# The current block's scores of attention units 2 and 3 in the HGRN bank, with new orders on ScalarE and VectorE, in a two-layer hybrid trunk

## The edit

The program order of TensorE stays as it is; what it waits for changes. The scores of units 2 and 3 against their own block go to `pc` instead of `pb`. `pc` must then be free of the last key-value product (a wait on `s_Ab` and `s_Sa`), and the next tile's HGRN scores wait for the last exponential of it. ScalarE takes the exponential of unit 1's own block and the state's decay ahead of the copy of the values and the tanh of the queries; the exponential of unit 2 against the block before and the square of the second half's HGRN outputs come ahead of the exponentials of the second half's cumulated decays; the exponential of unit 2's own block comes ahead of the square of x and the second tanh. VectorE does the first attention output ahead of the second scan. The four loads of mask constants count on a semaphore of their own, for which only their readers wait. Each cast of second-layer weights is cut in two halves at two places of the step.

```diff
@@ -164,6 +164,7 @@
 
         s_const0 = sem("const0")
         s_const = sem("const")
+        s_mask = sem("mask")
         s_gpost = sem("gpost")
 
         s_wg = [[sem("wg%d_%d" % (l, j)) for j in range(len(GROUPS))] for l in range(NL)]
@@ -245,8 +246,8 @@
         s_yn = sem("yn")
         s_yx = sem("yx")
 
-        n_const0, n_const = 2, 9
-        N_RECAST = len(GROUPS) + 4
+        n_const0, n_const, n_mask = 2, 5, 4
+        N_RECAST = 2 * (len(GROUPS) + 4)
 
         def steps():
 
@@ -303,8 +304,8 @@
                 load_x(1)
                 for i in range(2):
                     other = slice(64 - 64 * i, 128 - 64 * i)
-                    sp.dma_start(out=qa[:, i, :, other], in_=c_neg.rearrange("p (a r) -> p a r", a=8)).then_inc(s_const, 16)
-                    sp.dma_start(out=kTm[other, i].rearrange("p b h t -> p (b h t)"), in_=c_hide).then_inc(s_const, 16)
+                    sp.dma_start(out=qa[:, i, :, other], in_=c_neg.rearrange("p (a r) -> p a r", a=8)).then_inc(s_mask, 16)
+                    sp.dma_start(out=kTm[other, i].rearrange("p b h t -> p (b h t)"), in_=c_hide).then_inc(s_mask, 16)
                 for n, c, d in steps():
                     edge = n == NT - 1
                     if edge:
@@ -327,7 +328,7 @@
                         sp.wait_ge(s_q2, 3 * (n + 1))
                         after(sp, s_scc, 4 * n)
                         if n == 0:
-                            sp.wait_ge(s_const, 16 * n_const)
+                            sp.wait_ge(s_mask, 16 * n_mask)
                         sp.dma_start_transpose(out=qaT[:], in_=qa[:].rearrange("p g j r -> p (g j r)")).then_inc(s_qaT, 16)
                         after(sp, s_kT, 32 * n)
                         sp.dma_start_transpose(out=kS[:], in_=ka[:]).then_inc(s_kS, 16)
@@ -426,26 +427,40 @@
                                         start=True, stop=True)
                     ins.then_inc(s_K, 1)
 
-                def att_scores(u, block):
+                def att_scores(u, block, bank):
 
                     gg, jh = divmod(u, 2)
                     for h in range(2):
                         qs = slice(h * 64, (h + 1) * 64)
-                        ins = pe.matmul(pb[:].rearrange("p (a t) -> p a t", a=4)[:, :, qs], lhsT=kTm[:, gg, block, h, :],
+                        ins = pe.matmul(bank[:].rearrange("p (a t) -> p a t", a=4)[:, :, qs], lhsT=kTm[:, gg, block, h, :],
                                         rhs=qaT[:, 8 * gg + 4 * jh:8 * gg + 4 * jh + 4, qs], start=True, stop=True)
                     return ins
 
                 def att_prev(g, u):
+
                     if not first(g):
-                        after(pe, s_PTc, 4 * g + u)
-                        att_scores(u, 2 - 2 * (g % 2)).then_inc(s_scp, 1)
+                        k = with_prev(g) - 1
+                        if u < 3:
+                            after(pe, s_PTc, 4 * (g - 1) + 2 if u == 0 else 4 * g + u)
+                        after(pe, s_PTp, 4 * k + u)
+                        att_scores(u, 2 - 2 * (g % 2), pb).then_inc(s_scp, 1)
 
                 def att_cur(g, u):
-                    if first(g):
-                        after(pe, s_PTc, 4 * g + u)
+
+                    if u >= 2:
+                        if u == 2:
+                            pe.wait_ge(s_Ab, 2 * (g + 1))
+                            after(pe, s_Sa, 2 * with_next(g))
+                        else:
+                            pe.wait_ge(s_PTc, 4 * g + 3)
+                        att_scores(u, 1, pc).then_inc(s_scc, 1)
                     else:
-                        pe.wait_ge(s_PTp, 4 * (with_prev(g) - 1) + u + 1)
-                    att_scores(u, 1).then_inc(s_scc, 1)
+                        if first(g):
+                            after(pe, s_PTc, 4 * (g - 1) + 2 if u == 0 else 4 * g + 1)
+                            after(pe, s_PTp, 4 * with_prev(g - 1) if g > 0 else 0)
+                        else:
+                            pe.wait_ge(s_PTp, 4 * (with_prev(g) - 1) + u + 1)
+                        att_scores(u, 1, pb).then_inc(s_scc, 1)
 
                 def att_values(g, u):
                     gg = u // 2
@@ -481,12 +496,14 @@
                         proj_T(n, F_ + 1, P1, s_F)
                     if c == 0:
                         pe.wait_ge(s_const, 16 * n_const)
+                        pe.wait_ge(s_mask, 16 * n_mask)
                     if c is not None:
                         pe.wait_ge(s_kk, 2 * (c + 1))
                         pe.wait_ge(s_qq, 2 * c + 1)
                         if c > 0:
                             after(pe, s_Sa, 2 * with_next(c - 1))
                             pe.wait_ge(s_Ab, 2 * c)
+                            pe.wait_ge(s_PTc, 4 * c)
                         scores(c, 0)
                     if n is not None:
                         pe.wait_ge(s_tF, 2 * n + 1)
@@ -629,7 +646,7 @@
                 def exp_cur(g, u):
                     act.wait_ge(s_scc, 4 * g + u + 1)
                     after(act, s_pv, 4 * g + u - 1)
-                    act.activation(out=PTc[u % 2][:].rearrange("p a t -> p (a t)"), in_=pb[:], func=AF.Exp, scale=0.125).then_inc(s_PTc, 1)
+                    act.activation(out=PTc[u % 2][:].rearrange("p a t -> p (a t)"), in_=(pb, pc)[u // 2][:], func=AF.Exp, scale=0.125).then_inc(s_PTc, 1)
 
                 def square_o(g, h):
                     act.wait_ge(s_O, 2 * g + h + 1)
@@ -688,25 +705,25 @@
                         exp_bq(n, 0)
                     if c is not None:
                         exp_prev(c, 1)
+                        exp_cur(c, 1)
+                        if not last(c):
+                            decay(c)
                     if n is not None:
                         copy_va(n)
                         tanh_q(n, 0)
                     if c is not None:
-                        if not last(c):
-                            decay(c)
-                        exp_cur(c, 1)
                         exp_prev(c, 2)
+                        square_o(c, 1)
                     if n is not None:
                         exp_bk(n, 1)
                         exp_bq(n, 1)
                     if c is not None:
-                        square_o(c, 1)
+                        exp_cur(c, 2)
                     if n is not None:
                         if n + 1 < G:
                             square_x(n + 1)
                         tanh_q(n, 1)
                     if c is not None:
-                        exp_cur(c, 2)
                         if not last(c):
                             state_bf(c, 0)
                         exp_prev(c, 3)
@@ -919,11 +936,9 @@
                         out_hgrn(c, 0)
                         if not last(c):
                             state_add(c, 1)
+                        out_att(c, 0)
                     if n is not None:
                         scan(n, 1)
-                    if c is not None:
-                        out_att(c, 0)
-                    if n is not None:
                         silu_q(n, 0)
                         keys(n, 0)
                     if c is not None:
@@ -960,14 +975,19 @@
 
                 def recast(k):
 
+                    if not 0 <= k < N_RECAST:
+                        return
+                    k, half = divmod(k, 2)
+                    cc = slice(half * 4, half * 4 + 4)
                     if k < len(GROUPS):
                         c0, w = GROUPS[k]
-                        pool.dma_start(out=w1_in[:, 8 * OFF[k]:8 * (OFF[k] + w)].rearrange("p (c n) -> p c n", c=8),
-                                       in_=w_in[1].rearrange("(c p) n -> p c n", p=128)[:, :, c0:c0 + w]).then_inc(s_pre, 16)
+                        pool.dma_start(out=w1_in[:, 8 * OFF[k]:8 * (OFF[k] + w)].rearrange("p (c n) -> p c n", c=8)[:, cc],
+                                       in_=w_in[1].rearrange("(c p) n -> p c n", p=128)[:, cc, c0:c0 + w]).then_inc(s_pre, 16)
                     else:
                         h, q = divmod(k - len(GROUPS), 2)
-                        pool.dma_start(out=w1_out[:, h, q * 8:(q + 1) * 8],
-                                       in_=w_out[1].rearrange("(c p) n -> p c n", p=128)[:, q * 8:(q + 1) * 8, h * 512:(h + 1) * 512]).then_inc(s_pre, 16)
+                        cc = slice(q * 8 + half * 4, q * 8 + half * 4 + 4)
+                        pool.dma_start(out=w1_out[:, h, cc],
+                                       in_=w_out[1].rearrange("(c p) n -> p c n", p=128)[:, cc, h * 512:(h + 1) * 512]).then_inc(s_pre, 16)
 
                 def rstd(g, ss, r, n_el, s_in, s_mean, s_out, s_free):
                     pool.wait_ge(s_in, g + 1)
@@ -1054,6 +1074,7 @@
                         head_norm(c, 0)
                     if n is not None:
                         rotate(n, 2, kav, 2)
+                        recast(2 * (n - FIRST_RECAST))
                     if n == 0:
                         load_group(V_ + 1)
                         load_group(Z_)
@@ -1081,8 +1102,8 @@
```

(4 more changed lines are left out.)

## What the kernel has to compute

```python
def hybrid_layer(x, w_in, w_out, g_pre, g_post, lb, g_head, sinks):     # x: (16, 2048, 1024)
    h = rms_norm(x, g_pre)
    proj = einsum('bsd,de->bse', h, w_in)                               # 6400 columns
    q_h, f_h, i_h, z_h, q_a, k_a, v_a, z_a = split(proj)
    o_h = hgrn2(q_h, f_h, i_h, lb)          # 8 heads, S_t = diag(f_t) S_{t-1} + (1 - f_t) i_t^T, o_t = S_t^T q_t
    o_h = rms_norm(o_h, g_head) * silu(z_h)
    q_a, k_a = rotary(q_a), rotary(k_a)     # 16 query heads and 2 key heads of 64
    o_a = sliding_window_attention(q_a, k_a, v_a, sinks) * silu(z_a)    # window 128, softmax with a sink
    y = einsum('bse,ed->bsd', concat([o_h, o_a]), w_out)
    return x + rms_norm(y, g_post)
```

## Where the time went without the edit

| | before |
|---|---|
| time, median of 3 (lowest to highest) | 2434.0 us (2429.67 to 2438.82) |
| time of the profiled execution, span of its slowest core | 2438.34 us, 2436.8 us |
| TensorE matmul busy | 2240.6 us, 92% |
| VectorE busy | 1793.1 us, 74% |
| ScalarE busy | 1325.0 us, 54% |
| GpSimd busy | 1369.5 us, 56% |
| from 1800 to 2380 us: TensorE, VectorE busy | 560.32 us, 466.56 us of 580 |
| chain that ended last | PE 50%, DVE 22%, issue 14%, DMA 5%, ACT 5% |

### Profiler output for the unedited kernel

How to read it: one execution, slowest core, us unless ns; L and a number is a source line. 1 busy time by engine, 2 the same in 40 slices (tenths; PEclk the granted TensorE clock), 3 DMA queues, 4 the chain that set the end, 5 groups by cost and what they waited for, 6 DMA issues and landing times.

```text
span 2436.8 us, 67489 instructions; the slowest of 8 cores (2411.6 to 2436.8 us)
## 1 busy us (share of the span) xinstructions
PE 2240.6 (92%) x20320; PEld 1393.4 (57%) x20320; DVE 1793.1 (74%) x4664; ACT 1325.0 (54%) x2279; POOL 1369.5 (56%) x1497
## 2 busy tenths in 40 slices
PE   2479999989899999999999999999999999999996
PEld 1245566556565566656556656655655665566563
DVE  1167877777777877787778788778778877877873
ACT  1145565555555565565555556556555655655552
POOL 2145665655555655665555565566555556655652
PEclk8589999999999999999999999999999999999998
DMA  9955567677667655434496543543444344445432
GB/s 136 163 107 112 102 118 136 110 112 123 119 119 125 121 103 112 96 79 105 103 296 169 112 86 83 112 93 88 99 103 88 85 112 92 89 99 103 88 80 72
DMA packets 522530, 271.02 MB, mean 111 GB/s; under 512 B 460224, under 2 KB 495424, under 8 KB 520384
## 3 DMA queue, kind: packets, MB, share of 16 engines
q1 hardware_dynamic: 486848, 232.11, 44.4%
q0 software_dynamic: 35328, 34.61, 10.6%
HBM read 157.58 MB, written 50.86 MB: 86 GB/s over the span
## 4 chain that ended last, share of the span: by engine, by line
PE 50%; DVE 22%; issue 14%; DMA 5%; ACT 5%; SPq 2%; DVEq 1%; POOL 0%; ACTq 0%; POOLq 0%
PE P L394 26%; PE P L385 10%; PE P L469 9%; DVE lf L761 6%; DVE S L806 2%; DMA xk<-kkT 2%; DVE tR L847 2%; DVE tR L848 2%; DVE O_bf L819 2%; PE pb L434 2%; DMA Win<-w_in 2%; DVE O_bf L864 1%; DVE Mm L754 1%; ACT L594 1%; DVE tR L844 1%
## 5 line engine op out<-in xcount | busy, mean ns | idle before, releaser
L394 PE MATMUL P<-Win,xT 128*128 128x512 bf16 (+1 forms) x4608 | 1011.7, 372 | 41.0 <-DMA Win<-w_in 23.2
L394 PEld LDWEIGHTS P<-Win,xT 128*128 128x128 bf16 x4608 | 433.1, 99 | 489.5 <-issue 64.5
L385 PE MATMUL P<-xT,Win 128*128 128x128 bf16 x8192 | 496.7, 221 | 45.1 <-DVE xT L737 27.5
L385 PEld LDWEIGHTS P<-xT,Win 128*128 128x128 bf16 x8192 | 477.9, 99 | 63.4 <-issue 46.1
L469 PE MATMUL P<-Wout,OT 128*128 128x512 bf16 x2048 | 488.3, 382 | 5.1 <-DMA OT<-O_bf 5.0
L1005 POOL TENSOR_TENSOR qa<-tR 128x256 bf16<-128x256 f32 x128 | 94.1, 735 | 497.8 <-DVE tR L845 497.8
L469 PEld LDWEIGHTS P<-Wout,OT 128*128 128x128 bf16 x2048 | 192.6, 98 | 195.7 <-issue 11.9
L864 DVE SCALAR_TENSOR_TENSOR O_bf<-pms,rden,gate_a 128x64 bf16<-128x64 f32 x1024 | 219.9, 277 | 64.1 <-DVE rden L858 64.0
L1023 POOL TENSOR_TENSOR xr<-xr,tY 128x1024 f32<-128x1024 f32 x64 | 150.7, 2355 | 185.3 <-DVE tY L871 185.3
L632 ACT ACTIVATE PTc<-pb 128x512 bf16<-128x512 f32 x256 | 152.3, 595 | 181.2 <-PE pb L434 175.1
L627 ACT ACTIVATE PTp<-pb 128x512 bf16<-128x512 f32 x240 | 142.3, 593 | 166.9 <-PE pb L434 166.9
(11 more groups left out here) (82 smaller groups left out, 3649.2 us busy)
## 6 DMA issues: line engine op xcount, KB each, us to landing
xt<-x SPq DMA_DIRECT2D x64, 512.0 KB, 4.4
xr<-x SPq DMA_DIRECT2D x64, 512.0 KB, 3.5
x<-xr SPq DMA_DIRECT2D x32, 512.0 KB, 6.7
out<-xr SPq DMA_DIRECT2D x32, 512.0 KB, 3.0
Win<-w_in POOLq DMA_DIRECT2D x12, 1024.0 KB, 22.8
w_in<-w_in POOLq DMA_DIRECT2D x12, 1024.0 KB, 13.4
Win<-w_in SPq DMA_DIRECT2D x12, 1024.0 KB, 11.8
kTm<-kS SPq DMA_DIRECT2D x128, 64.0 KB, 2.2
```

What stands on the lines that cost most here:

```text
L385: ins = pe.matmul(bank[:, hh * 128:(hh + 1) * 128], lhsT=Wg[j][:, c, hh * 128:(hh + 1) * 128], rhs=xT[:, c, :], start=(c == 0), stop=(c == 7))
L394: ins = pe.matmul(bank[:, 0:w], lhsT=xT[:, c, :], rhs=Wg[j][:, c, :], start=(c == 0), stop=(c == 7))
```

## Timing with the edit

About level: a run takes 0.26% less time than it did.

The changed kernel took 2429.1 us (median of 22 runs, 2426.17 at the lowest) against 2435.8 us before (22 runs). The ratio is 0.9974 with a 95% interval of 0.9962 to 0.9986: faster by a quarter of a per cent, 6.7 us by the medians, where 44 us had been forecast. In the profiled execution the slowest core spans 2425.2 us (2436.8 before), but the mean of the eight cores is 2421.3 us against 2421.5: in these two executions the typical core takes as long as ever, and only the slowest one became shorter.

The account below looks back on a forecast made before the run. The prediction took TensorE, about 97% busy over most of the second layer, as the bound, so only its remaining waits could go: 32 + 11 + 6 - 5 = 44 us, giving 2390 us, range 2355 to 2420.

Parts of the forecast that it names:

- 43 us of waits: TensorE's waits counted as gain: 32 us for score exponentials and 11 us for the first attention outputs.
- The score waits of 36.9 us would go, 32 of them as time: TensorE's 57 waits for exponentials in the one score bank; earlier exponential and second bank to save 32 of 36.9 us.
- the first outputs ahead of the scan would bring 11 us: TensorE's 15.8 us waiting for first attention outputs to leave their bank; moved ahead of VectorE's scan, 11 us counted.
- 5 us taken off for waits that return: Second half's scan stands behind four output multiplies (1.1 us), so its exponentials, keys and queries come later: 5 us lost.
- The start brings 6 us: 14.7 us wait for a tanh behind mask constants; only 6 counted, as weights still to land cost another 23.2 us.
- The halved casts bring nothing: Second layer's weight casts, each cut in two halves: counted as no gain.
- The strongest way to end slower: VectorE cannot recover 1.1 us before TensorE needs next projections' banks: 70 us cost against 49 saved, 2455 us; slower 0.08.

## Review

### Why the prediction was wrong

**The main cause.** The prediction took 43 us of waits off TensorE, priced what would come back at 5 us, and forecast 2390 us; the kernel went from 2435.8 to 2429.1 us. TensorE's waits were removed where they had been, but a step is a loop through VectorE, which works without waiting for another engine from the rotary to the second silu of the queries, and that stretch was made longer. Medians over all cores and the plain steps (36 to 62), in us; the first three lines count from the start of VectorE's weighting of x:

```
                                              before    changed
start of the rotary                            12.89      13.27
end of the second silu of the queries          30.94      31.66
start of TensorE's value projection            31.55      31.80
VectorE's stretch, rotary to second silu       18.05      18.38
   of it the second scan                        1.22       1.55
from the silu to the value projection           0.61       0.14
TensorE from there to the next rotary          16.86      17.11
step                                           35.52      35.64
```

In the changed kernel the value projection starts 0.14 us after the silu, and on the slowest core it waits for VectorE in 60 of 64 steps. Before, it started 0.61 us after it, so only 0.61 - 0.14 = 0.47 us a step, 28 us over 60 steps, could have been gained with VectorE's stretch as it stood. Of that the longer scan took 0.33 us, and 0.245 us went to a new wait of TensorE's gate projection for the norm of y, VectorE's normalisation of the output projection, which now came later: -0.47 + 0.33 + 0.245 is about +0.1, and the step went from 35.52 to 35.64 us. By means over the same steps the gap behind the silu changed by -0.45 us, VectorE's stretch by +0.15 and TensorE's by +0.30, and the step is 35.68 us in both kernels.

The experiments bear this out with one reservation. With the square of x moved ahead of the late exponentials the wait for the norm went and the step fell by 0.24 us to 35.40: that term is shown. With the state's decay done in one multiply on GpSimd, which ends before the scan begins, the scan was back at 1.22 us and the step fell to 35.31 us, the time to 0.9898 of that before: the collision with the decay is shown to cost time. But there VectorE's stretch fell by 0.73 us, since a small copy behind the scan became shorter too, and the wait for the norm grew by 0.37 us; that the step fell by just the 0.33 us of the scan is luck, and no run takes the scan's 0.33 us away alone.

**Why the scan became longer.** The new order gives GpSimd the state's decay earlier and VectorE the scan later, so a decay is running when the scan begins: it has run for 0.57 us of its 1.04, and the scan takes 1.55 us in plain steps. In the cast steps, where the half cast put into the middle of GpSimd's queue (0.82 us) shifts the decay once more, the scan's median is 2.07 us (1.55 in steps 22 to 29 of the same layer, without casts), and these steps became 35.93 us where the kernel without the new orders, but with the same halved casts, has 35.53. Before, the two met as well, but the scan was ahead by 0.01 us (start us, duration us, what):

```profile
1799.90 1.21 DVE L761 TENSOR_TENSOR_SCAN lf<-m,lf 128x512 f32<-128x512 bf16 x1
1799.91 2.04 POOL L1016 TENSOR_TENSOR S<-S,ab 128x512 f32<-128x512 f32 x1 [1.52 <-ACT ab L614]
```

There the scan kept its 1.21 us, and the decay took 2.04 us in place of 1.04. In 40 of the 208 plain steps read before the change, a decay was ahead even then, so the 1.22 us rested on a margin of a hundredth of a microsecond, which the prediction did not look at. The Trainium skill, "SBUF — State Buffer", section "Who interferes with whom", states that a VectorE instruction with two SBUF inputs contends with a GpSimd instruction that reads SBUF, and that the order of issue decides which of them blocks. The trace agrees: the scan reads two SBUF tiles, and begun 0.04 us after a 1.04 us decay it took 2.08 us, 0.87 more than the 1.21 us that it took when it began first.

**Where the measured 6.7 us came from.** From the parts that the prediction had counted least. With the halved casts and the mask constants' own semaphore alone, and none of the orders or the bank, the ratio was 0.9958; with the whole change it was 0.9974. The two intervals of the ratio overlap, so the times alone do not show that the orders and the bank cost anything. The steps do: between steps 4 and 21 the mean core took 610.4 us before, 603.4 with those two parts alone and 611.2 with the whole change, so there the orders and the bank gave back 7.8 us; these are single executions, but the scan alone, 1.72 us in the mean cast step against 1.21, makes 0.51 us a step or some 8 us.

**The steps of the prediction, one by one.**

- *The score waits of 36.9 us would go, 32 of them as time, and the first outputs ahead of the scan would bring 11 us.* The score waits went: 3.8 us are left. But a wait taken away is time only if nothing else is due at the same moment. This is the first step that failed: the waits were summed on TensorE alone, and VectorE's stretch up to TensorE's next meeting with it was not laid beside them. 43 us were counted where the slack was 0.47 us a step, 28 us. The wait for outputs rose from 15.8 to 52.3 us, since TensorE now arrives early at the second output. The move of the first outputs was needed in the plain steps (with it undone a step took 36.38 us) but not in the cast steps (35.70 us against 35.93).
- *5 us taken off for waits that return.* This is the second step that failed, and the one that took the whole gain. In the plain steps the longer scan and the wait for the norm of y cost 0.33 + 0.245 us, 34 us over 60 steps, or 27 us by the means. In TensorE's list on the profiled cores, 36.5 us came back for outputs (52.3 - 15.8), and 11.5 us for the silu, which had been 0.4. With 28 us of slack, 3 us of the start and only the 5 us off, the time would have been about 2410 us, an estimate from these rows that lies inside the stated range.
- *The start brings 6 us.* About half: the third tile starts 3.3 us earlier in the mean (147.0 against 150.3), 4.6 us with the halved casts and the semaphore alone. The 14.7 us wait went, and TensorE's waits for weights, all in the first 130 us, grew from 23.2 to 34.8 us on the profiled cores, as the prediction had allowed for.
- *The halved casts bring nothing.* Wrong. Before, the slowest core waited 16.4 us for transposed keys, and the time is that of the slowest core; over the eight cores these waits were 7.7 us in the mean, and 1.6 to 2.6 us in each of the eight kernels with halved casts. With the halved casts and the semaphore alone the slowest core's stretch from step 4 to 21 went from 620.0 to 604.6 us. The two parts were not run apart, but the constants are loaded once, at the start.
- *The strongest way to end slower: VectorE cannot give back the 1.1 us of outputs put ahead of the scan.* It named the right engine and the right place, with the wrong price and reason. With the short instructions ahead of the four multiplies the outputs hold the scan back by about 1.5 us; the order of the two within VectorE's stretch does not change its length, the collision with GpSimd does, by 0.33 us.

**What stays open.** The bank and the orders were not run each alone on the kernel with halved casts; the changed kernel with one bank was 0.17 us a step slower, so the bank pays only for what the orders need. Why the layer's edge, steps 30 to 34, became longer (144.3 to 147.8 us in the mean; 148.4 with the halved casts and the semaphore alone) was not tried; TensorE's wait for the norm of y there rose from 2.2 to 4.7 and 4.6 us. With the square of x early and the keys of the first half late together, the step was 36.03 us where the two loops alone would have given 34.8 to 35.0; the traces show VectorE's norm of x and keys stretched beside GpSimd's multiply there (0.75 to 1.33 us, 0.68 to 1.75 us), but this was not isolated.

### What to carry to other kernels

Before the waits of the busiest engine are summed as a gain, find where it next meets the engine it waits for, and read that engine's unbroken stretch up to there: here the slack was 0.47 us a step, where the score wait that was removed was 0.62 us in the mean plain step and 43 us in all had been counted. Moving an instruction on one engine moves what it releases on another; look up what will then run beside it and which of the two will begin first, since here that decided which of them took longer. Where the slowest of several cores sets the time, look at what only that core waits for.

### What the runs showed of the hardware that was not expected

- The same scan of 128x512 took 1.21 us when it began 0.01 us ahead of a state decay of GpSimd (which then took 2.04 us in place of 1.04) or with none beside it, 1.55 us when begun 0.57 us into a decay of 1.04, and 2.08 us when begun 0.04 us into one; the decay that began during this last scan was itself stretched, to 1.77 us.
- The copy of 128x4 behind that scan took 0.75 us with a decay running and 0.17 us without.
- A keys multiply took 0.68 us, and 1.75 us beside GpSimd's multiply of the queries; a norm of x 0.75 and 1.33 us.
- Casts of 1024 KB landed 13.4 us after their issue in the median, and those in halves of 512 KB in 6.6 us (7.8 us in the kernel with only the halves and the semaphore); waits for transposed keys were 7.7 us on the mean core with the first, and 1.6 to 2.6 us with the second.
